# Two-layer streaming encoder step: first modulation slabs in two sets, folded square sums, sample state moved up

**Profiler page.** How to read it: one execution, slowest core, us unless ns; L and a number is a source line. 1 busy time by engine, 2 the same in 40 slices (tenths; PEclk the granted TensorE clock), 3 DMA queues, 4 the chain that set the end, 5 groups by cost and what they waited for, 6 DMA issues and landing times.

```text
span 1718.3 us, 26287 instructions
## 1 busy us (share of the span) xinstructions
PE 1662.6 (97%) x9487; PEld 1387.1 (81%) x9487; DVE 1284.7 (75%) x1484; ACT 1045.1 (61%) x1177; POOL 94.7 (6%) x58
## 2 busy tenths in 40 slices
PE   5999999999989999999999999999999999999997
PEld 3888579999978866978888888888888788788885
DVE  2676346666465745588898898898898998988996
ACT  2453335444345443566777777777777777777774
POOL 0000100000000010000010010010010010100100
PEclk9999999999999999999999999999999999999998
DMA  9772455445446323589999999999999999999993
GB/s 365 284 297 81 156 201 188 166 155 190 163 153 242 124 80 114 202 302 358 377 347 384 358 363 390 366 366 383 344 392 386 342 374 379 347 396 357 362 378 117
DMA packets 111403, 486.70 MB, mean 283 GB/s; under 512 B 9974, under 2 KB 10134, under 8 KB 98912
## 3 DMA queue, kind: packets, MB, share of 16 engines
q1 hardware_dynamic: 106128, 475.71, 74.4%
q0 software_dynamic: 5200, 9.97, 2.0%
HBM read 480.66 MB, written 12.53 MB: 287 GB/s over the span
## 4 chain that ended last, share of the span: by engine, by line
PE 89%; DVE 5%; ACT 2%; issue 2%; DMA 1%; SPq 0%; POOL 0%; DVEq 0%; ACTq 0%; POOLq 0%
PE bank L1171 17%; PE bank L1150 11%; PE bank L1152 11%; PE bank L1151 11%; PE bank L675 8%; PE bank L677 7%; PE bank L676 7%; PE bank L720 2%; PE bank L683 2%; DVE u_lo L2249 2%; PE bank L1160 1%; PE bank L849 1%; PE bank L912 1%; PE bank L690 1%; ACT u_hi L1558 1%
## 5 line engine op out<-in xcount | busy, mean ns | idle before, releaser
L2249 DVE TENSOR_TENSOR u_lo<-xring,u_hi 128x2048 fp32r<-128x2048 f32 x335 | 764.3, 2289 | 92.8 <-ACT u_hi L1558 88.0
L1558 ACT ACTIVATE u_hi<-xring 128x2048 fp32r<-128x2048 f32 x335 | 640.6, 1915 | 51.3 <-PE bank L1171 48.4
L1150 PE MATMUL bank<-u_hi,hg_hi 128*128 128x512 f32 x896 | 362.4, 404 | 4.8 <-DVE u_lo L2249 4.8
L1152 PE MATMUL bank<-u_hi,hg_lo 128*128 128x512 f32 x896 | 350.7, 391 | 0.0
L1151 PE MATMUL bank<-u_lo,hg_hi 128*128 128x512 f32 x896 | 349.8, 390 | 0.0
L1150 PEld LDWEIGHTS bank<-u_hi,hg_hi 128*128 128x128 f32 x896 | 168.2, 188 | 41.8 <-DVE u_lo L2249 7.8
L1152 PEld LDWEIGHTS bank<-u_hi,hg_lo 128*128 128x128 f32 x896 | 168.2, 188 | 36.2
L1151 PEld LDWEIGHTS bank<-u_lo,hg_hi 128*128 128x128 f32 x896 | 168.7, 188 | 31.2
L675 PE MATMUL bank<-hm_hi,wm_hi 128*128 128x288 f32 x464 | 143.5, 309 | 10.0 <-DVE hm_lo L1714 6.9
L1171 PE MATMUL bank<-u_hi,at_hi 128*128 128x512 f32 x444 | 137.4, 391 | 2.1 <-DVE at_lo L2332 2.1
L676 PE MATMUL bank<-hm_hi,wm_lo 128*128 128x288 f32 x464 | 138.3, 298 | 0.0
(11 more groups left out here) (350 smaller groups left out, 2411.2 us busy)
## 6 DMA issues: line engine op xcount, KB each, us to landing
xring<-w_moe SPq DMA_DIRECT2D x336, 1024.0 KB, 7.2
ring<-w_ada SPq DMA_DIRECT2D x32, 1536.0 KB, 6.8
ring<-w_win SPq DMA_DIRECT2D x22, 1024.0 KB, 7.4
ring<-w_up SPq DMA_DIRECT2D x22, 1024.0 KB, 4.8
ring<-w_down SPq DMA_DIRECT2D x8, 1408.0 KB, 6.1
ring<-w_wo SPq DMA_DIRECT2D x8, 1024.0 KB, 4.8
ring<-w_wqb SPq DMA_DIRECT2D x2, 1152.0 KB, 6.3
ring<-w_wkvb SPq DMA_DIRECT2D x2, 1024.0 KB, 5.7
```

What stands on the lines that cost most here:

```text
L1150: mm(banks[p % 2][:, :], hg_hi[:, k], w_hi, start=k == 0, stop=False)
L1152: last = mm(banks[p % 2][:, :], hg_lo[:, k], w_hi, start=False, stop=k == KD - 1)
L1558: A(u_hi[:, split_at(p, c)], xring[:, r * UNITW:(r + 1) * UNITW], ACT.Copy).then_inc(sem("u_hi_done"), counts)
L2249: v.tensor_tensor(u_lo[:, s], xring[:, r * UNITW:(r + 1) * UNITW], u_hi[:, s].bitcast(F32), ALU.subtract).then_inc(sem("u_lo_done"), counts)
```

**Timings so far.**

| | us |
|---|---|
| median of three runs | 1723.74 (1720.69 to 1725.46) |
| profiled execution: its own time | 1720.09 |
| profiled execution: span | 1718.3 |
| TensorE busy | 1662.6 (97%) |
| TensorE weight loads busy | 1387.1 (81%) |
| VectorE busy | 1284.7 (75%) |
| ScalarE busy | 1045.1 (61%) |
| GpSimd busy | 94.7 (6%) |

**Task.**

```python
mod = einsum('bd,dn->bn', silu(c), ada_w[l]) + ada_b[l]
sh1, sc1, g1, sh2, sc2, g2 = split(mod, 6)
h = rms(x, norm1_w[l]) * (1 + sc1) + sh1
y, state, ckv, kpe = token_mixers(h, ...)     # HGRN2 recurrence and latent attention
x = x + g1 * y
h = rms(x, norm2_w[l]) * (1 + sc2) + sh2
f = swiglu(h)  if l == 0  else  moe(h)        # dense, then 2 of 8 experts
x = x + g2 * f
# rms(x, w) = x * rsqrt(mean(x*x) + eps) * w
# s_new = exp(b_last) * s0 + k_dec^T v        # per group: prompt and sample
```

**Modification.** The first six modulation slabs are split into two sets (slabs 0 to 3, 4 and 5), each turned and summed by itself. TensorE multiplies slab 0, does four square sums, slab 1, four square sums, then slabs 2 and 3, then 4 and 5. VectorE and ScalarE make operand tiles 0 to 3 with the first set and 4 to 7 with the second. For three norms (layer 0's second, layer 1's first and second) VectorE adds the squares of tiles 1 to 5 to those of tile 0, and TensorE sums three tiles where it summed eight; the first norm stays as it was. The sample's new state is made right behind the prompt's last one. The diff, blank lines and some context left out:

```diff
...
 ADA = 16
-ADA_AT = {("start", 0): 6, ("n2", 0): 2, ("h1", 1): 1}
+ADA_AT = {("start", 0): 1, ("start", 1): 1, ("start", 2): 2, ("start", 3): 2, ("n2", 0): 2, ("h1", 1): 1}
 ADA_AT.update({("win", 0, p): 1 for p in range(3, 18, 2)})
...
-ADA_SETS = ((0, 6), (6, 14), (14, 23), (23, 28), (28, 32))
-ADA_TURN = {("start", 0): 0, ("win", 0, 19): 1, ("n2 behind", 0): 2, ("win", 1, 17): 3, ("att", 1, 4): 4}
+ADA_SETS = ((0, 4), (4, 6), (6, 14), (14, 23), (23, 28), (28, 32))
+ADA_TURN = {("start", 2): 0, ("start", 3): 1, ("win", 0, 19): 2, ("n2 behind", 0): 3, ("win", 1, 17): 4, ("att", 1, 4): 5}
+STARTS = [("start", i) for i in range(4)]
...
     steps, n = {}, 0
-    places = [("start", 0)]
+    places = list(STARTS)
     for l in range(DEPTH):
...
 SHIFTED = {(0, 0): 0, (1, 0): 1}
+FOLDED = {(0, "n2"): 0, (1, "n1"): 1, (1, "n2"): 2}
 TH = T + 2
...
     return (3,) if (l, which) == (0, 0) else (1, 3, 5)
+
+
+def gains_before(l, which):
+
+    return NORMS[l, which] + (NORMS[l, which] > 0)
...
-STREAM = [("ada", 0, n, 3072) for n in ada_slabs(("start", 0))]
+STREAM = [("ada", 0, n, 3072) for place in STARTS for n in ada_slabs(place)]
 for _l in range(DEPTH):
...
         if l == 0:
+            ada(("start", 0))
             use(("ss", 0, "n1"))
-            ada(("start", 0))
+            for place in STARTS[1:]:
+                ada(place)
         ada(("h1", l))
...
                         use(("g2", g, f))
-            if k == 4:
+            if k == KD - 1:
                 use(("ss", l, "n2"), 7 if l == 0 else None)
...
+            def sum_folded(l, name):
+
+                o = use(("ss", l, name))
+                for k in (0, KD - 2, KD - 1):
+                    if k:
+                        pe.wait_ge(sem("x_squared"), KD * (2 * l + (name == "n2")) + k + 1)
+                    else:
+                        pe.wait_ge(sem("squares_folded"), (KD - 3) * (FOLDED[l, name] + 1))
+                    last = mm(o[:, 0:T], ones, sq8_f[:, k * T:(k + 1) * T], start=k == 0, stop=k == KD - 1)
+                full(last, ("ss", l, name))
+
             def keep_busy(o, n):
...
                 if l == 0:
-                    for k in range(KD):
-                        sum_x_square(0, "n1", k)
                     pe.wait_ge(sem("cond_silu"), 1)
-                    modulation(("start", 0))
+                    for i, place in enumerate(STARTS):
+                        modulation(place)
+                        if i < 2:
+                            for k in range(4 * i, 4 * i + 4):
+                                sum_x_square(0, "n1", k)
                 modulation(("h1", l))
...
                     tile_product(first + k)
-                    if k >= 4:
-                        for kk in range(3) if k == 4 else (k - 2,):
-                            sum_x_square(l, "n2", kk)
...
                 if l == DEPTH - 1:
-                    for k in (KD - 2, KD - 1):
-                        sum_x_square(l, "n2", k)
+                    sum_folded(l, "n2")
                     rows_of("xt", xT, 1)
...
                             modulation(("n2 behind", 0))
-                            for kk in (KD - 2, KD - 1):
-                                sum_x_square(0, "n2", kk)
+                            sum_folded(0, "n2")
                         pe.wait_ge(sem("operand_lo"), KD * NORMS[0, 1] + k + 1)
...
                         full(last, ("down", k))
-                        if k >= 2:
-                            sum_x_square(1, "n1", k - 2)
-                    for k in (KD - 2, KD - 1):
-                        sum_x_square(1, "n1", k)
+                    sum_folded(1, "n1")
             logits = use(("logits",))
...
-            def round_tiles(l, which, hi):
+            def round_tiles(l, which, hi, ks=range(KD)):
                 mine = tiles_by_scalar(l, which)
-                act.wait_ge(sem("gain_ready"), NORMS[l, which] + 1)
+                act.wait_ge(sem("gain_ready"), gains_before(l, which) + 1 + (l == 0 and ks[0] > 0))
...
-                for k in range(KD + 1):
-                    if k in mine:
+                for k in (*ks, ks[-1] + 1):
+                    if k in mine and k in ks:
                         shifted(k)
...
                         round_weights((NP + KD) * l + 2)
-                    if k:
+                    if k > ks[0]:
                         rounded(k - 1)
...
                 if k == 0:
-                    act.wait_ge(sem("gain_ready"), NORMS[0, 1] + 1)
+                    act.wait_ge(sem("gain_ready"), gains_before(0, 1) + 1)
                     A(tiles(h_hi[:, :], KD)[:, :, T:TH], mods[0][:, 24:32, :], ACT.Copy)
...
                     finish_norm(l, "n1", D)
-                    modulation_rows(("start", 0))
                     nc.scalar.preload_act_table_set("sigmoid_and_others")
+                    modulation_rows(("start", 2))
+                    round_tiles(l, 0, hm_hi, range(4))
+                    modulation_rows(("start", 3))
                     for j in range(2):
                         round_weights(j)
-                    round_tiles(l, 0, hm_hi)
+                    round_tiles(l, 0, hm_hi, range(4, KD))
                 else:
...
-                early = (l, which) == (0, 0)
-                if early:
+                def gains(a, b):
+
+                    for g in range(2):
+                        last = v.scalar_tensor_tensor(gain[l][:, which, a:b, g], mods[l][:, c + a:c + b, g], 1.0,
+                                                      V(l, vn + a, b - a), ALU.add, ALU.mult)
+                    link(last)
+                    dve.sem_inc(sem("gain_ready"), 1)
+
+                if (l, which) == (0, 0):
                     dve.wait_ge(rstd_ready, r + 1)
...
                         scale(k)
-                    modulation_sums(("start", 0))
-                for g in range(2):
-                    last = v.scalar_tensor_tensor(gain[l][:, which, :, g], mods[l][:, c:c + 8, g], 1.0, V(l, vn, 8),
-                                                  ALU.add, ALU.mult)
-                link(last)
-                dve.sem_inc(sem("gain_ready"), 1)
+                    dve.wait_ge(sem("x_scaled"), before + KD)
+                    dve.sem_inc(normed, 1)
+                    modulation_sums(("start", 2))
+                    gains(0, 4)
+                    shift(0)
+                    shift(1)
+                    rest(0)
+                    shift(2)
+                    for k in range(1, 4):
+                        rest(k)
+                    modulation_sums(("start", 3))
+                    gains(4, KD)
+                    shift(4)
+                    weights()
+                    for k in range(4, KD):
+                        if k + 1 < KD:
+                            shift(k + 1)
+                        rest(k)
+                    return
+                gains(0, KD)
                 dve.wait_ge(rstd_ready, r + 1)
                 for k in range(KD + 3):
-                    if k < KD and not early:
+                    if k < KD:
                         scale(k)
...
                 dve.sem_inc(sem(signal), 1)
+
+            def fold_square(l, name, k):
+
+                if not 1 <= k <= KD - 3:
+                    return
+                n = (KD - 3) * FOLDED[l, name] + k
+                dve.wait_ge(sem("x_squared"), KD * (2 * l + (name == "n2")) + k + 1)
+                if n > 1:
+                    dve.wait_ge(sem("squares_folded"), n - 1)
+                v.tensor_tensor(sq8_f[:, 0:T], sq8_f[:, 0:T], sq8_f[:, k * T:(k + 1) * T], ALU.add
+                                ).then_inc(sem("squares_folded"), 1)
...
                 new_state(1, "state_last")
+                new_state(2, "state_new")
                 for j in range(8):
...
                         mixed(j)
-                    if j == 0:
-                        new_state(2, "state_new")
                 for g, (t0, n) in enumerate(TB):
...
                             up_piece_rest(0, 0, u)
+                    fold_square(l, "n2", k - 2)
                     add_gated(l, ("wo", l, k), k, 16, "x1_ready")
...
                             k = d // DOWN_PIECES
+                            fold_square(1, "n1", k - 2)
                             add_gated(0, ("down", k), k, 40, "ffn_x_ready")
```

**Outcome.** Run time went down by 0.83%.

| | us |
|---|---|
| before, median (lowest to highest) | 1722.28 (1720.69 to 1725.46), 4 runs |
| after, median (lowest to highest) | 1706.09 (1704.91 to 1709.54), 4 runs |
| ratio after to before | 0.9917, 95% interval 0.9903 to 0.9931 |
| profiled execution after: its own time, span | 1709.54, 1707.6 |

The kernel is faster by 0.83%, 14.3 us of 1722.3, by the ratio; the two medians of the table, of four runs each that spread over some 5 us, are 16.2 us apart. Run once more beside other runs of before, the same kernel had 0.9922 (0.9906 to 0.9937).

What follows compares the result with a forecast made beforehand. With TensorE busy 97% of the span, work taken off it and its standing time were what counted. Start 5, sums 9 and state 1 made 15 us: 1723.7 - 15 = 1709 us, range 1702 to 1718.

Steps and rivals of the forecast that it cites:

- The start, 5 us forecast: Start of the kernel: first product of the input projection near 42 us instead of 45.60, next seven steps unheld; 5 us gained.
- main step: Start: slab 0 multiplied before the sums, ring slots free about 5 us earlier, last slab landing about 3 us sooner.
- The forecast's second step: Input projection: the seven steps after the first product no longer wait for VectorE; part of the 5 us.
- The square sums, 9 us forecast: Three norms: 15 sums removed from TensorE, 11.3 us where it is the limit, cut to 9 us in all.
- the price of one sum: Square sums: eight cost 6.03 us at the start, so 0.75 us was taken for each of the 15 removed.
- not half: Layer 0's output projection: VectorE already ends last there, so only about half of that norm's gain was counted.
- The wait of 1.1 us: Read as TensorE waiting in layer 0's output projection, a sign that VectorE already ends last there.
- The fear on the other side: VectorE's in-order queue: additions delay residual additions, first norm later; 15 x 0.45 us plus some 3 us, about 1732 us; slower 0.04.
- The sample's state, 1 us forecast: Sample's new state made earlier: TensorE's wait of 1.9 us for it in layer 1; 1 us gained.
- the count of the waits: TensorE's waits for the sample's state: one was counted, 1.9 us in layer 1.

**Why the prediction was right, and where its sum was not.**

The time was forecast as 15 us less, and 14.3 us was measured (1706.1 us, ratio 0.9917), but two of three terms were wrong and made up for each other: that the sum came out so near was luck. The main cause of the gain is that TensorE stands less: it no longer waits for the sample's state in both layers (5.7 us less with that edit alone), and the first modulation slabs hold up the first layer's products less long (4.8 us less with that edit alone). The third part, the folded square sums, is worth about 1.4 us of the whole.

- **The start, 5 us forecast: right in size and in its main step.** With the slabs in two sets and nothing else changed the kernel had 0.9972 of the time, 4.8 us less (2.9 to 6.7 by the interval). The main step is the one forecast: slab 0 is multiplied before the square sums, ring slots come free earlier (the DMA share from 24 to 28 us is 1.01 instead of 0.53), the last slab is multiplied at 34 instead of 37 us, and the first half of the operand is ready at 36.6 us (35.5 in the profile of the whole change). The first product began at 40.0 us with that edit alone and at 41.7 us in the profiled execution of the whole change, instead of 45.6. The forecast's second step, some 1.4 of the 5 us because the next seven steps would no longer wait for VectorE, didn't show: from its first product to its last the input projection takes 88.4 us before and 88.2 after. Not in the forecast was the clock: from 32 to 52 us TensorE was granted 0.66 to 0.83 in four profiles with the old order and 0.91 to 1.00 in four with the new one. How much of the 4.8 us that makes isn't shown. What holds the first product now isn't the operand: VectorE makes the low parts of its weights only behind the second set's sums, from 38.7 us on with that edit alone and from 40.4 in the whole change, 1.2 us for the first, and the product begins 0.1 us behind that.
- **The square sums, 9 us forecast: mis-sized.** The step that failed is the price of one sum: eight sums took 6.03 us at the start, where TensorE does nothing else, and 0.75 us each was carried to sums that stand between other products. Even in a row of sums that was too high: the first eight of the sixteen records there took 564 to 848 ns, the others 406, and the kernel after does four such sums in 2.21 us, 0.55 us each. (Why the first ones were slower isn't shown; the clock column of the profile reads 1.00 there.) Between other products a sum costs 0.14 us in the down projection, since it partly fills a gap at the change of tile: without a sum 0.40 us pass there from one product to the next, and 0.13 elsewhere. In layer 0's output projection the six removed sums turned into waits (2.6 us in four, 0.5 in one before) for weights whose rounding on ScalarE and subtraction on VectorE set the pace, so all of that norm's gain was lost and not half. The wait of 1.1 us that was read as a sign of this belongs to the dense layer's weights, at 282.6 us, and not to the output projection. And as three sums are now done among the dense layer's first products where two were, that stage got 0.55 us longer. With only the squares folded the kernel had 1.0 of the time (0.9986 to 1.0014); the whole change without them was 1.4 us slower by the medians, and 1.45 by the stages. The fear on the other side, that VectorE's additions of 0.45 us hold up the residual additions (about 1732 us; its terms add up to 1733.5), didn't come true: in layer 0's output projection VectorE still stood 10.4 us waiting for ScalarE.
- **The sample's state, 1 us forecast: mis-sized.** The step that failed is the count of the waits. One wait was counted, since the rows read covered layer 1 and the later part of layer 0; the same wait of 1.9 us stood at 169.8 us in layer 0, just ahead of the window that was read. Then the price of one was too low: the stretch from the second key product to the value products takes 17.0 us without the wait and 19.2 with it, 2.2 us in each layer, as the state stood in VectorE's queue behind a key and a mixing step that themselves waited for ScalarE. The two waits make 4.4 us of the 5.7. The likely rest is the clock: right behind the wait the granted clock of a stretch of 6 us read 0.78 in layer 0, a share of it at 1.2 instead of 2.4 GHz, and the way from the second key product to the value products took 20.9 us. That happened behind two of six such waits that were profiled, 1.7 us each; for two waits in an execution that makes 1.1 us, an estimate from few cases. Four filler products in the wait, with the state as late as ever, gave 2.2 us back (0.5 to 3.8), though not all of that needs to come from these stretches.
- **The sum.** Singly measured, the parts make 4.8 + 5.7 us, and the folds within the whole 1.4: 11.9 us. Slabs and state together measured 12.4 us instead of 10.5, and the whole 14.3 and, again, 13.4 us. The intervals are about 2 us wide on either side, so whether the parts help each other beyond their sum stays open.

On the clock the Trainium skill, "TensorE: Matmul & The Clock Gate", Part 1, says that half rate is the default state, that activity releases it, and that the same kernel does a different number of its first products at half rate from one run to the next. The profiles show such differences later in the kernel too: the same code with the same wait of 1.9 us was followed by a lower clock in layer 0 of one kernel's execution, in layer 1 of another's and in neither layer of a third's, at 1.7 us each time.

**What to carry to other kernels.**

Price an operation in the stretch where it stands: a small product that fills a gap between tiles costs a quarter of what it costs in a row of its own kind (0.14 against 0.55 us), and taking it away may only uncover the next chain. A wait in one layer of a repeated structure should be looked for in all of them, over the whole span, before it is counted once. And an in-order queue is worth reading for results that are ready early but stand behind steps that wait: moving one group of four short operations up gave as much here (5.7 us) as reordering the whole start (4.8).

**What the runs showed of the hardware.**

- A square sum (two records of 406 ns each) takes 0.55 us in a row of its own kind (four in 2.21 us), and 0.14 us of TensorE's time at the change of tile in a stream of products that begin every 0.13 us. In the first row of sums of the kernel before, half of the records took 564 to 848 ns, and the mean of a sum was 0.75 us.
- A wait of 1.9 us of TensorE, among short products, was followed by a lower granted clock in two of six cases: 0.78 over 6 us behind it in one execution, 1.00 in another kernel's with the same wait. Each such fall made the stretch 1.7 us longer (20.87 against 19.18 us). With fillers in the wait it wasn't seen in either layer of the one profile taken, and none of ten runs with them took more than 1720.8 us, where 11 of 35 without took more than 1721.
- One profile of a kernel is therefore no measure of a stage to better than some 2 to 5 us here: the kernel with only the squares folded showed 4.8 us less than before in a stretch of layer 0 in which it changes nothing.
